# Up projection of a gated ConvFFN: eight block products in place of a plain product, or seven by Strassen's scheme

## The chip, the cores and the metric

The kernel runs on one core of one Trainium2 chip. The time is device microseconds (us) of one execution; the median of three runs stands for a kernel. TensorE, VectorE, ScalarE and GpSimd are written PE, DVE, ACT and POOL as in the profile; SP issues most of the DMAs.

## The reference

One layer of a diffusion backbone over 1024 latent and 128 context tokens (1152 in all), width 1024. The change lies in the second half, the gated ConvFFN:

```
h = modulate(layer_norm(x), sh2, sc2)              # 1152 x 1024
a, g = split(h @ w_up, 2)                          # w_up: 1024 x 5632, D_FF = 2816
g = depthwise_conv_3x3(g on the 16 x 64 grid) + b_dw   # context rows: centre row of the taps only
ffn = (gelu(g) * a) @ w_down                       # 2816 x 1024
x = layer_norm(ALPHA * x + g2 * ffn, ln2_g, ln2_b)
```

## The kernel before

**Split numbers.** Every large product is done in a reduced format of 32 bits (fp32r) with both operands split into a high and a low part: `hi` is a rounded copy made by ACT, `lo = full - hi` is a subtraction (tensor_tensor, two SBUF inputs) by POOL or DVE. A product is three matmuls: hi x hi, hi x lo, lo x hi.

**Up projection.** D_FF is cut into FT = 22 tiles of 128 columns. The stationary operand is a 128x128 block of w_up, the moving operand is h2hi or h2lo (features on partitions, tokens along the free axis). A tile has four units: gate columns, lower and upper half of the 1024 features (q = 0, 1), then value columns (q = 2, 3). A unit is 3 groups of 384 tokens x 4 blocks x 3 matmuls = 36 matmuls of 384 columns, so a tile is 144. Banks 0 to 2 collect the gate, banks 3 to 5 the value, 7 serves small products. Tile 0 is done together with the last normalisations (`first_group`, L1090), tiles 1 to 21 in loops (`up_tile`, L1126).

**The other engines in a tile.** SP loads four 128x512 blocks of w_up into `raw` (each as soon as the `lo` of the block before it in that slot is formed) and in 16 of the tiles a block of w_ada. ACT makes four `whi`, copies the gate out of PSUM to `gs` (L1535) and applies gelu (L1541). POOL makes four `wlo` (L1598 is the line of its helper for all subtractions). DVE does the depthwise convolution into `acc`: a scaled copy (L2303), eight shifted multiply-adds (L2307, scalar_tensor_tensor with `gs` and `acc` as inputs, up to 1008 columns each), two for the context (L2311, 127 columns), each waiting for the one before; in 16 tiles two multiply-adds of w_ada (L2297); and at the tile's end u = acc * value, the value read from PSUM (L2319). `u` (22 tiles x 1152 tokens) stays in SBUF.

**Down projection.** For three groups of 384 tokens and 22 feature tiles, u is the stationary operand and two 128x512 halves of w_down the moving one: 18 matmuls of 512 columns for each feature tile (L1151 to L1153). ACT and DVE make the hi and lo of w_down and of u; for the first four units and first four u tiles POOL does the lo.

The order on each engine is written out by hand; semaphores count units (`pe_unit`), hi parts (`whi_ready`) and lo parts (`wlo_pool`, `wlo_dve`). The order of ACT within a tile before is:

```
hi(q=0) ; hi(q=1) ; wait conv_ready(i-1) ; gs <- PSUM ; hi(q=2) ; hi(q=3) ; wait conv_ready(i) ; gelu(i)
```

Of the kernel before, what the change touches and what calls it, by code (L numbers as in the profile page):

```python
# [10 lines left out]
P = 128  # L11
DM = 1024
# [26 lines left out]
U_DOWN = U_UP + FT * 4  # L39
U_END = U_DOWN + NG * FT * 2  # L40
GU = 2 * FT
DRING = 8
USRING = 4
# [17 lines left out]
NTAP = 9  # L61
DIR = 64
# [43 lines left out]
def layer(nc, x_prompt, x_sample, c, state_C, state_n, state_m, c_ctx, w_ada, b_ada, w_in, b_gates,  # L106
          w_qk_conv, hn_g, w_pool, pool_scale, w_out, ln1_g, ln1_b, w_up, w_dw, b_dw, w_down,
          ln2_g, ln2_b, inv_count, y_prompt, y_sample, new_C, new_n, new_m, scan_rows, gate_rows, pool_out, x1_rows):
    with ExitStack() as stack, nc.allow_non_contiguous_dma(reason="normaliser column of the state, stabiliser rows"):
# [121 lines left out]
        u = place("u", [P, FT, T], u_at)  # L231
        top[0] = u_at + 4 * FT * T
        gs = place("gs", [P, T])
        acc = place("acc", [P, T])
        ushi = place("ushi", [P, 2, GN], dt=F32R)
        uslo = place("uslo", [P, 2, GN], dt=F32R)
        assert top[0] <= nc.sbuf_usable_end, (top[0], nc.sbuf_usable_end)

        adaw2 = place("adaw2", [P, AC], u_at + 4 * (FT - 4) * T)
        aacc2 = place("aacc2", [P, N_ADA3, 2, AC], u_at + 4 * (FT - 4) * T + 4 * AC)  # L240
        top[0] = M0
        zt = place("zt", [P, 4, DM])
# [98 lines left out]

        def chain(engine, semaphore):
# [49 lines left out]
        def lo_ready(n):  # L392
# [46 lines left out]
        def _(sp):  # L439
# [167 lines left out]

            load_up(None, 0)
# [6 lines left out]
            for tile in range(1, 1 + N_ADA3 * KT):  # L615
                blk, k = divmod(tile - 1, KT)
                if tile > 1:
                    load_up(tile, P * tile)
                sp.wait_ge(ada3_used, tile)
                sp.dma_start(adaw2[:, :], w_ada[0, k * P:(k + 1) * P, 5 * DM + blk * AC:5 * DM + (blk + 1) * AC]  # L620
                             ).then_inc(ada3_in, 16)
            with sp.Fori(N_ADA3 * KT, FT - 1) as tile:
                load_up(tile + 1, P * tile + P)
            sp.wait_ge(growT_ready, 3)
            sp.dma_start(gate_rows, growT2[:, :]).then_inc(gate_out, 16)

            def load_down(q, row, free, count):
                sp.wait_ge(free, count)
                sp.dma_start(raw[:, q, :], w_down[0, bass.ds(row, P), (q % 2) * UC:(q % 2 + 1) * UC]).then_inc(raw_in[q], 16)

# [11 lines left out]
            for g in range(NG):  # L642
                peeled = 8 if g == 0 else 0
                for r in range(peeled):
                    load_down(r % 4, r // 2 * P, *lo_ready(U_DOWN + r - RAWN))
                for first, last in ((2, 4), (4, 6), (6, 8), (8, FT // 2)) if g == 0 else ((0, 5), (5, 6), (6, 8), (8, FT // 2)):
                    with sp.Fori(first, last) as pair:
                        for q in range(4):
                            free, count = lo_ready(U_DOWN + g * GU + 8 + q)
                            load_down(q, pair * (2 * P) + q // 2 * P, free, 4 * pair + (count - 8 - RAWN))  # L650
# [33 lines left out]
        def _(pe):  # L684
# [37 lines left out]
            def acc_cols(bank, col, acc):  # L722

                for b in range(AB):
                    for w in both:
                        last = mm(ps[:, bank, col + 2 * b:col + 2 * b + 2], acc[:, w, b * P:(b + 1) * P], pick[:, w, :],  # L726
# [3 lines left out]
            def ada1_acc_cols(a):  # L730
# [4 lines left out]
                acc_cols(7, 2 * ACC_BLOCKS[a] * AB, (aacc0, aacc)[a]).then_inc(pe_ada, 1)  # L735
# [14 lines left out]
            def ada2_cols(j):  # L750

                pe.wait_ge(ada_used, 4 * (j + 1))
                acc_cols(6, 2 * (4 + j) * AB, aacc).then_inc(pe_ada, 1)
# [360 lines left out]
            def up_tile(i):  # L1114
                for q in range(4):
                    ready, count = lo_ready(U_UP + q)
                    pe.wait_ge(ready, 4 * i + count)
                    if q == 0:
                        pe.wait_ge(g_out, i)
                    if q == 2:  # L1120
                        pe.wait_ge(u_ready, i)
# [17 lines left out]
            nc.tensor.transpose(ps[0:2 * KT, 7, 0:P], adaT[:, A_G2:A_G2 + KT, :].rearrange("p k w -> p (k w)"), ident[:, :]
                                ).then_inc(pe_grows, 1)  # L1140
            with pe.Fori(FT - 3, FT) as i:
                up_tile(i)
# [12 lines left out]
            for g in range(NG):  # L1155
                n0, kt0 = U_DOWN + g * GU, g * FT
                if g == 0:

                    for i in range(GT):
                        if i == 1:  # L1160
                            pe.wait_ge(g_out, FT)
                        if i == 2:
                            pe.wait_ge(u_ready, FT)
# [61 lines left out]
        def _(act):  # L1225
# [297 lines left out]
            def up_tile(i, first=False, last_tile=False):  # L1523
                if first:
                    act.wait_ge(pe_unit, U_UP + 2)
                    fn(gs[:, :].rearrange("p (g n) -> p g n", g=NG), ps[:, 0:3, 0:GN], ACT.Copy).then_inc(g_out, 1)
                for q in (2, 3) if first else range(4):

                    m = q + 2
                    act.wait_ge(raw_in[m % 4], 16 * i + 16 * (U_UP // 4 + 1 + m // 4))  # L1530
                    act.wait_ge(pe_unit, U_UP + 2 if first else 4 * i + (U_UP + q + 1))
                    fn(whi[:, m % 2, :], raw[:, m % 4, :], ACT.Copy).then_inc(whi_ready, 1)  # L1532
                    if q == 1:
                        act.wait_ge(conv_ready, i)
                        fn(gs[:, :].rearrange("p (g n) -> p g n", g=NG), ps[:, 0:3, 0:GN], ACT.Copy).then_inc(g_out, 1)  # L1535
                if not last_tile:
                    gelu(i)

            def gelu(i):
                act.wait_ge(conv_ready, 1 * i + 1)  # L1540
                fn(acc[:, :], acc[:, :], ACT.Gelu_apprx_tanh, bias=taps[:, NTAP:NTAP + 1]).then_inc(gelu_ready, 1)  # L1541

            up_tile(0, first=True)
            with act.Fori(1, FT - 3) as i:
# [919 lines left out]
```

## Time and profile before

| | |
|---|---|
| median of 3 runs | 1445.71 us (1441.9 to 1447.19) |
| profiled execution | 1444.76 us, span 1443.0 us |
| PE busy | 1353.7 us, 94% |
| DVE, ACT, POOL busy | 941.1 us (65%), 475.2 us (33%), 384.6 us (27%) |
| up projection after tile 0 | about 619.8 to 1151.1 us of the span |
| down projection | about 1155 to 1429 us |

The span is from the first to the last instruction. A matmul's duration in the profile includes its latency, and matmuls overlap; the pace of a stream is the distance from one start to the next. A duration of DVE or POOL includes what it waits inside the instruction.

### The profile page before, as it was taken

How to read it: one execution, taken by the hardware profiler on the slowest of the kernel's cores; microseconds unless marked ns; L12 is line 12 of the kernel's file. 1: busy time of each engine (PE TensorE's matmuls, PEld its weight loads, DVE VectorE, ACT ScalarE, POOL GpSimd, SP SyncE). 2: the span in 40 equal slices, each digit the busy share in tenths (PEclk: the TensorE clock that was granted, in tenths of full speed). 3: DMA queues.
4: the chain of work that ended last, by engine and by line, in shares of the span. 5: the costliest groups of instructions: out<-in, count | busy, mean ns of one | idle time of the engine just before them, and what ended most of it. 6: DMA issues, size and time to landing. Idle time of an engine off the chain costs nothing.

```text
span 1443.0 us, 20320 instructions
## 1 busy us (share of the span) xinstructions
PE 1353.7 (94%) x7391; PEld 1250.5 (87%) x7391; DVE 941.1 (65%) x1430; ACT 475.2 (33%) x809; POOL 384.6 (27%) x283
## 2 busy tenths in 40 slices
PE   5899999799987899999999999999999999999995
PEld 3689899689986778899999999999999988788784
DVE  7566669664576788676766657575564754764846
ACT  5432123425446544522121211112111244343440
POOL 1002998224242211322222223232222310000000
PEclk9899999999999999999999999999999999999998
DMA  9432322462324622111111111111111165273551
GB/s 339 123 88 81 84 66 72 153 179 77 89 76 183 203 89 87 61 52 51 58 51 51 51 58 51 50 52 51 37 44 44 37 212 189 88 250 99 183 175 50
DMA packets 137723, 145.49 MB, mean 101 GB/s; under 512 B 8423, under 2 KB 99651, under 8 KB 137411
## 3 DMA queue, kind: packets, MB, share of 16 engines
q1 hardware_dynamic: 137182, 139.97, 30.8%
q0 software_dynamic: 288, 4.72, 0.8%
q8 instruction: 34, 0.56, 0.2%
q14 instruction: 22, 0.18, 0.0%
q10 hardware_dynamic: 197, 0.06, 0.0%
HBM read 129.90 MB, written 14.82 MB: 100 GB/s over the span
## 4 chain that ended last, share of the span: by engine, by line
PE 77%; DVE 12%; issue 4%; ACT 3%; DMA 3%; POOL 1%; SPq 0%; DVEq 0%; POOLq 0%; ACTq 0%
PE ps L1126 36%; PE ps L815 10%; PE ps L1151 6%; PE ps L1153 6%; PE ps L1152 6%; DVE qk L2005 2%; DVE aacc L2023 2%; PE ps L767 2%; DMA adaw<-in_w_ada 1%; PE ps L1035 1%; PE ps L1037 1%; PE ps L1036 1%; PE ps L726 1%; PE ps L1090 1%; PE ps L707 1%
## 5 line engine op out<-in xcount | busy, mean ns | idle before, releaser
L1126 PE MATMUL ps<-h2hi,whi 128*128 128x384 f32 x1008 | 337.7, 335 | 1.5 <-POOL wlo L1598 1.5
L1126 PE MATMUL ps<-h2lo,whi 128*128 128x384 f32 x1008 | 337.5, 335 | 0.0
L1126 PE MATMUL ps<-h2hi,wlo 128*128 128x384 f32 x1008 | 337.4, 335 | 0.0
L1598 POOL TENSOR_TENSOR wlo<-raw,whi 128x512 fp32r<-128x512 f32 x103 | 172.9, 1680 | 432.3 <-ACT whi L1532 401.8
L2307 DVE SCALAR_TENSOR_TENSOR acc<-gs,taps,acc 128x945 f32<-128x945 f32 (+2 forms) x176 | 237.1, 1347 | 6.2
L1126 PEld LDWEIGHTS ps<-h2hi,whi 128*128 128x128 f32 x1008 | 189.7, 188 | 2.0 <-POOL wlo L1598 1.9
L1126 PEld LDWEIGHTS ps<-h2hi,wlo 128*128 128x128 f32 x1008 | 189.8, 188 | 0.0
L1126 PEld LDWEIGHTS ps<-h2lo,whi 128*128 128x128 f32 x1008 | 189.7, 188 | 0.0
L1532 ACT ACTIVATE whi<-raw 128x512 fp32r<-128x512 f32 x86 | 54.1, 632 | 365.7 <-PE ps L1126 365.7
L815 PE MATMUL ps<-h1hi,whi 128*128 128x384 f32 x432 | 155.3, 359 | 0.0
L815 PE MATMUL ps<-h1lo,whi 128*128 128x384 f32 x432 | 147.5, 341 | 0.0
L815 PE MATMUL ps<-h1hi,wlo 128*128 128x384 f32 x432 | 147.4, 341 | 0.0
L1746 POOL TENSOR_TENSOR rstd<-mv,neghalf 128x1 f32<-128x1 f32 x27 | 25.1, 928 | 346.7 <-DVE mv L2204 338.7
L1151 PE MATMUL ps<-dhi,ushi 128*128 128x512 f32 x294 | 114.8, 390 | 0.8 <-DVE uslo L2378 0.8
L1152 PE MATMUL ps<-dlo,ushi 128*128 128x512 f32 x294 | 114.6, 390 | 0.0
L1153 PE MATMUL ps<-dhi,uslo 128*128 128x512 f32 x294 | 114.6, 390 | 0.0
L2373 DVE TENSOR_TENSOR dlo<-raw,dhi 128x512 fp32r<-128x512 f32 x96 | 67.0, 710 | 65.7 <-ACT dhi L1584 64.3
L2301 DVE COPY taps<-dwc 128x9 f32 (+1 forms) x22 | 5.2, 236 | 148.7 <-ACT gs L1535 142.9
L2023 DVE SCALAR_TENSOR_TENSOR aacc<-adaw,colv,aacc 128x512 f32<-128x512 f32 x84 | 85.2, 1054 | 2.7 <-DMA adaw<-in_w_ada 2.0
L815 PEld LDWEIGHTS ps<-h1hi,whi 128*128 128x128 f32 x432 | 83.5, 193 | 2.2 <-issue 0.5
L815 PEld LDWEIGHTS ps<-h1lo,whi 128*128 128x128 f32 x432 | 83.5, 193 | 1.9 <-issue 0.6
L815 PEld LDWEIGHTS ps<-h1hi,wlo 128*128 128x128 f32 x432 | 83.2, 193 | 0.0
(323 smaller groups left out, 2313.7 us busy)
## 6 DMA issues: line engine op xcount, KB each, us to landing
raw<-in_w_down SPq DMA_DIRECT2D x132, 256.0 KB, 2.8
raw<-in_w_up SPq DMA_DIRECT2D x88, 256.0 KB, 2.9
adaw<-in_w_ada SPq DMA_DIRECT2D x24, 512.0 KB, 4.0
raw<-in_w_in SPq DMA_DIRECT2D x40, 256.0 KB, 4.2
adaw<-in_w_ada SPq DMA_DIRECT2D x8, 1024.0 KB, 10.7
Dm<-scan_rows SPq DMA_DIRECT2D x18, 256.0 KB, 4.8
zt<-x_rows SPq DMA_DIRECT2D x9, 512.0 KB, 5.3
xt<-in_x_sample SPq DMA_DIRECT2D x8, 512.0 KB, 4.8
```

Source lines behind the costliest of these rows:

```text
L767: last = mm(ps[:, 3 * tile + g, 0:GN], a[:, n % 2, k * P:(k + 1) * P], b[:, kk, grp(g)], start=(kk == 0 and a is whi and b is h1hi), stop= ...
L815: last = mm(ps[:, bank, 0:GN], a[:, n % 2, k * P:(k + 1) * P], b[:, kk, grp(g)], start=(kk == 0 and a is whi and b is h1hi), stop=(kk == K ...
L1126: last = mm(ps[:, 3 * (q // 2) + g, 0:GN], a[:, q % 2, k * P:(k + 1) * P], b[:, kk, grp(g)], start=(kk == 0 and a is whi and b is h2hi), s ...
L1151: mm(out, hi_u[:, tok], hi_w, start=start, stop=False)
L1152: mm(out, hi_u[:, tok], lo_w, start=False, stop=False)
L1153: return mm(out, lo_u[:, tok], hi_w, start=False, stop=stop)
L1532: fn(whi[:, m % 2, :], raw[:, m % 4, :], ACT.Copy).then_inc(whi_ready, 1)
L1598: return nc.gpsimd.tensor_tensor(out, full, hi_part.bitcast(F32), ALU.subtract)
L2005: last = stt(dst[:, o], src[:, i_], w[a], dst[:, o], ALU.mult, ALU.add)
L2023: last = stt(out, src, s_col, out, ALU.mult, ALU.add)
L2307: step(stt(lat3[1][:, ro, co], lat3[0][:, ri, ci], taps[:, tap:tap + 1], lat3[1][:, ro, co], ALU.mult, ALU.add), 3 + m)
L2373: tt(lo_w, raw[:, m, :], hi_w.bitcast(F32), ALU.subtract).then_inc(wlo_dve, 1)
```

## The change

Two tiles (0 and 1) stay plain. For the other 20, w_up's tile is seen as a 2x2 matrix of blocks (gate or value columns by lower or upper features) and h2 as a 2x2 matrix (lower or upper features by first or second 576 tokens), and their product is formed by Strassen's scheme in Winograd's form: seven products in place of eight, with sums before and after.

- **Tokens, once:** DVE forms four sums T0 to T3 of quarters of h2 (`t_sum`, 4 x 576 = 2304 columns, ten instructions); ACT makes `thi` (`t_hi`), POOL three of the `tlo` (`t_lo`) and DVE one.
- **Weights, in every tile:** POOL forms four sums of blocks (`s_sum`, 128x512) and the low parts of all seven operands (`s_low`); ACT makes seven hi parts (`s_hi`). hi and lo have a ring of four slots. The fourth raw block gets a second buffer.
- **PE, in every tile:** seven products of 2 x 4 x 3 = 24 matmuls of 288 columns, 168 in place of 144. They go to three pairs of banks PA (products 0, 3), PB (2, 4, 6), PC (1, 5).
- **Sums of products:** ACT copies PA after product 0 into PB (`x1_copied`), where product 2 then accumulates, PC after product 1 to `val`, PB after product 2 to `x2`; DVE adds PB to `val` after product 4 (`c22_added`, needed by product 6) and `x2` to PC after product 5 (`c12_added`, needed by the next tile's product 1).
- **Convolution:** the scaled copy moves from DVE to ACT (`acc_init`), after `c12_added`; the other steps of tile i run on DVE in the frame of tile i+1 (`gs`, `acc` and `val` have two buffers). u = acc * val now reads SBUF only.
- **u:** no room is left for u in SBUF. SP writes each u tile to memory (590 KB, `store_u`) and in the down projection reads it back in blocks of 128x384 (`load_u`, two buffers).
- **Down:** POOL does the lo of the first ten units and first five u tiles.

```diff
-            def up_tile(i):
-                for q in range(4):
...
-                    for g in range(NG):
-                        for k in range(KT // 2):
...
+            def seven(b, jj):
+                j, done = N_BODY * b, jj + 1
+                for n, (bank, (b_hi, b_lo), _) in enumerate(PRODUCTS):
+                    pe.wait_ge(wlo_pool, s_lo(b, jj, n))
+                    if n == 0:
+                        pe.wait_ge(g_out, j + (N_PLAIN + jj))
+                    elif n == 1:
+                        pe.wait_ge(val_copied, V_0 + N_PLAIN)
+                        pe.wait_ge(c12_added, j + (A_0 + jj))
+                    elif n == 2:
+                        pe.wait_ge(x1_copied, j + (X_0 + done))
+                    elif n == 4:
+                        pe.wait_ge(x2_copied, j + (X_0 + done))
+                    elif n == 5:
+                        pe.wait_ge(x5_copied, j + (C_0 + done))
+                    elif n == 6:
+                        pe.wait_ge(c22_added, j + (C_0 + done))
...
+                    for c_ in range(2):
+                        for k in range(KH):
...
+                            mm(out, hi_w[:, ks], b_hi[:, k, cols], start=(n < 2 and k == 0), stop=False, skip_group_check=True)
+                            mm(out, hi_w[:, ks], b_lo[:, k, cols], start=False, stop=False, skip_group_check=True)
+                            last = mm(out, lo_w[:, ks], b_hi[:, k, cols], start=False, stop=(k == KH - 1),
+                                      skip_group_check=True)
...
# ACT, one tile
+            def seven(b, jj, end=False):
+                formed(b, jj, 0)
+                act.wait_ge(val_copied, j + (V_0 + N_PLAIN + jj))
+                fn(ps[:, PB:PB + 2, 0:TC], ps[:, PA:PA + 2, 0:TC], ACT.Copy).then_inc(x1_copied, 1)
+                s_hi(b, jj, 4)
...
+                s_hi(b, jj, 5)
...
+                s_hi(b, jj, 6)
+                formed(b, jj, 3)
+                act.wait_ge(conv_ready, j + (N_PLAIN + jj - 1))
+                fn(halves(gs[:, par, first]), ps[:, PA:PA + 2, 0:TC], ACT.Copy).then_inc(g_out, 1)
+                    next_hi(b, jj, 0)
+                gelu(j + (N_PLAIN + jj - 1), 1 - par)
+                    next_hi(b, jj, 1)
+                    next_hi(b, jj, 2)
+                act.wait_ge(c12_added, j + (A_0 + jj + 1))
+                act.wait_ge(u_out[par], 8 * j + (UO_0 + 16 * ((N_PLAIN + jj) // 2)))
+                acc_init(j + (N_PLAIN + jj), par)
+                formed(b, jj, 6)
+                fn(halves(val[:, par, first]), ps[:, PB:PB + 2, 0:TC], ACT.Copy).then_inc(val_copied, 1)
+                    next_hi(b, jj, 3)
...
# ACT, before the loop (from tile 1's gate on)
+            gelu(0, 0)
+            act.wait_ge(g_out, 2)
+            acc_init(1, 1)
+            t_hi(3)
+            act.wait_ge(pe_unit, U_S - 1)
+            s_hi(0, 0, 0)
...
+            for n in range(1, 4):
+                s_hi(0, 0, n)
+            t_hi(2)
...
# POOL, one tile: low parts 4, 5, 6, then for the next tile sum 0, low 0, ... sum 3, low 3
+            def ahead(b, jj):
+                for n in range(4):
+                    s_sum(b, jj, n)
+                    s_low(b, jj, n)
...
# POOL, before the loop
+            lo(U_UP + 4)
+            lo(U_UP + 5)
+            t_lo(0)
+            lo(U_UP + 6)
+            lo(U_UP + 7)
+            t_lo(1)
+            s_sum(0, 0, 0)
+            s_low(0, 0, 0)
+            s_sum(0, 0, 1)
+            s_low(0, 0, 1)
+            t_lo(3)
+            s_sum(0, 0, 2)
+            s_low(0, 0, 2)
...
# DVE
+            def seven(b, jj, blk=None):
+                j, par = N_BODY * b, jj % 2
+                i = j + (N_PLAIN + jj)
+                conv(j + (N_PLAIN + jj - 1), 1 - par)
+                if blk is not None:
+                    ada3(b, jj, blk)
+                dve.wait_ge(pe_unit, s_unit(b, jj, 4) + 1)
+                dve.wait_ge(x5_copied, j + (C_0 + jj + 1))
+                c22 = two(val[:, par, second])
+                tt(c22, c22, ps[:, PB:PB + 2, 0:TC], ALU.add).then_inc(c22_added, 1)
+                u_make(j + (N_PLAIN + jj - 1), 1 - par)
+                load_taps(i)
+                dve.wait_ge(pe_unit, s_unit(b, jj, 5) + 1)
+                dve.wait_ge(x2_copied, j + (X_0 + jj + 1))
+                tt(two(gs[:, par, second]), two(x2[:, :]), ps[:, PC:PC + 2, 0:TC], ALU.add).then_inc(c12_added, 1)
+
+            load_taps(0)
+            dve.wait_ge(h2lo_ready, NT)
+            t_sum(0)
+            t_sum(1)
+            t_sum(3)
+            conv(0, 0)
+            t_sum(2)
+            u_make(0, 0)
```

## Rows read from the trace of the kernel before

**Rows 1.** The page: busy shares, slices with PE's clock, shares of the chain
```profile
PE 1353.7 (94%) x7391; PEld 1250.5 (87%) x7391; DVE 941.1 (65%) x1430; ACT 475.2 (33%) x809; POOL 384.6 (27%) x283
PEclk9899999999999999999999999999999999999998
PE 77%; DVE 12%; issue 4%; ACT 3%; DMA 3%; POOL 1%; SPq 0%; DVEq 0%; POOLq 0%; ACTq 0%
```

**Rows 2.** Chain in order of time (start, us, what), the up projection and its end
```profile
342.50 1.79 PE ps L905 x16
...
619.24 2.19 POOL wlo L1598
...
1152.06 1.86 POOL wlo L1598
```

**Rows 3.** Busy time by window: us, each engine's busy (instructions), clock, DMA share, GB/s
```profile
634.00:1021.00 387.00, 386.99 (x2232) 386.99 (x2233) 258.13 (x285) 72.86 (x92) 108.96 (x62) 1.00 0.18 55
...
1160.00:1200.00 40.00, 40.00 (x178) 33.11 (x177) 20.65 (x33) 18.21 (x33) 1.27 (x1) 1.00 0.65 207
```

**Rows 4.** Timeline of PE in the down projection: start, duration, 15 starts apart in all
```profile
1239.75 0.39 PE L1151 MATMUL ps<-dhi,ushi 128*128 128x512 f32 x1
...
1242.93 0.39 PE L1153 MATMUL ps<-dhi,uslo 128*128 128x512 f32 x1
```

**Rows 5.** Timeline of one tile, POOL and DVE: start, duration, instruction
```profile
709.91 1.29 POOL L1598 TENSOR_TENSOR wlo<-raw,whi 128x512 fp32r<-128x512 f32 x1 [4.46 <-ACT whi L1532]
712.18 10.94 DVE L2307 SCALAR_TENSOR_TENSOR acc<-gs,taps,acc 128x945 f32<-128x945 f32 x8
716.16 2.17 POOL L1598 TENSOR_TENSOR wlo<-raw,whi 128x512 fp32r<-128x512 f32 x1 [4.95 <-ACT whi L1532]
717.21 2.13 DVE L2307 SCALAR_TENSOR_TENSOR acc<-gs,taps,acc 128x960 f32<-128x960 f32 x1
...
723.15 1.65 DVE L2311 SCALAR_TENSOR_TENSOR acc<-gs,taps,acc 128x127 f32<-128x127 f32 x2
```

**Rows 6.** Durations (min/median/max ns) by line: POOL's subtraction, the steps of the convolution
```profile
L1598 POOL TENSOR_TENSOR wlo<-raw,whi x103: 1264/1773/2247, 249.5 to 1152.1; 128x512 fp32r<-128x512 f32 x103
...
L2307 DVE SCALAR_TENSOR_TENSOR acc<-gs,taps,acc x176: 1201/1218/2181, 618.2 to 1151.6; 128x945 f32<-128x945 f32 x88, 128x1008 f32<-128x1008 f32 x44, 128x960 f32<-128x960 f32 x44
...
L2311 DVE SCALAR_TENSOR_TENSOR acc<-gs,taps,acc x44: 350/353/1267, 630.1 to 1154.1; 128x127 f32<-128x127 f32 x44
```

**Rows 7.** Timeline elsewhere: a wide POOL subtraction beside DVE, and DVE reading PSUM
```profile
493.73 1.28 DVE L2142 TENSOR_TENSOR wo_s<-raw,wo_s 128x512 fp32r<-128x512 f32 x2
495.40 3.59 POOL L1598 TENSOR_TENSOR mixlo<-qk,mixhi 128x1536 fp32r<-128x1536 f32 x1 [2.54 <-ACT mixhi L1436]
495.88 3.66 DVE L2142 TENSOR_TENSOR wo_s<-raw,wo_s 128x512 fp32r<-128x512 f32 x1 [0.26 <-ACT wo_s L1430]
...
1155.89 2.53 POOL L1598 TENSOR_TENSOR dlo<-raw,dhi 128x512 fp32r<-128x512 f32 x2
1156.39 1.35 DVE L2319 TENSOR_TENSOR u<-acc,ps 128x1152 f32<-128x1152 f32 x1 [1.32 <-ACT acc L1541]
```

**Rows 8.** Groups of the up projection: count, busy us, mean ns, idle before
```profile
L2297 DVE SCALAR_TENSOR_TENSOR aacc<-adaw,cpair,aacc 128x512 f32<-128x512 f32 x32 | 22.6, 749 | 0.6
L1541 ACT ACTIVATE acc<-acc,taps 128x1152 f32<-128x1152 f32 x21 | 26.5, 1260 | 66.1 <-DVE acc L2311 66.1
L1535 ACT ACTIVATE gs<-ps 128x1152 f32<-128x1152 f32 x21 | 23.4, 1116 | 0.0
L1532 ACT ACTIVATE whi<-raw 128x512 fp32r<-128x512 f32 x85 | 53.5, 632 | 360.1 <-PE ps L1126 360.1
```

**Rows 9.** Timeline around the end of tile 0: start, duration, instruction, idle before
```profile
610.01 1.22 DVE L2238 TENSOR_TENSOR h2lo<-h2f,h2hi 128x1024 fp32r<-128x1024 f32 x1 [6.81 <-ACT h2hi L1508]
615.78 1.13 ACT L1526 ACTIVATE gs<-ps 128x1152 f32<-128x1152 f32 x1 [5.80 <-PE ps L1090]
```

**Rows 10.** Timeline of PE at the start of the down projection
```profile
1155.07 0.47 PE L1151 MATMUL ps<-whi,ushi 128*128 128x512 f32 x1 [3.81 <-POOL uslo L1598]
...
1155.76 0.63 PE L1153 MATMUL ps<-whi,uslo 128*128 128x512 f32 x1
```

**Rows 11.** DMA issues: count, KB each, median us to landing
```profile
raw<-in_w_up SPq DMA_DIRECT2D x88, 256.0 KB, 2.9
...
x_rows<-yt SPq DMA_DIRECT2D x7, 512.0 KB, 2.6
```

More of the change, by code:

```diff
@@ L38 @@
 U_UP = U_OUT + KT * 2
-U_DOWN = U_UP + FT * 4
+N_PLAIN = 2
+U_S = U_UP + 4 * N_PLAIN
+N_PROD = 7
+N_BODY = 4
+U_DOWN = U_S + N_PROD * (FT - N_PLAIN)
+BODIES = (FT - N_PLAIN) // N_BODY
+assert BODIES * N_BODY == FT - N_PLAIN and U_UP % 4 == 0 and U_DOWN % 4 == 0
+TH = T // 2
+TC = TH // 2
 U_END = U_DOWN + NG * FT * 2
@@ L1139, in _ @@
[L1139 to L1142, printed above, removed]
+            for jj in range(N_BODY):
+                if jj == N_BODY - 2:
+                    pe.wait_ge(ada_b, 2)
+                    nc.tensor.transpose(ps[0:2 * KT, 7, 0:P], adaT[:, A_G2:A_G2 + KT, :].rearrange("p k w -> p (k w)"),
+                                        ident[:, :]).then_inc(pe_grows, 1)
+                seven(BODIES - 1, jj)
@@ L1521, in _ @@
             modulate2(NT - 1)
[L1523 to L1544, printed above, removed]
-                up_tile(i)
-            act.wait_ge(pe_grows, 3)
-            fn(growT2[:, :], ps[0:2 * KT, 7, 0:P], ACT.Copy).then_inc(growT_ready, 1)
-            with act.Fori(FT - 3, FT - 1) as i:
-                up_tile(i)
@@ new lines, in acc_init, with plain_hi, t_hi @@
+            def acc_init(i, par):
+                act.wait_ge(conv_step, N_STEP * i + 1)
+                fn(acc[:, par, :], gs[:, par, :], ACT.Copy, scale=taps[:, 4:5]).then_inc(acc_begun, 1)
+            def plain_hi(n, free):
+                raw_wait(act, n)
+                act.wait_ge(pe_unit, free)
+                fn(whi[:, n % 2, :], raw[:, n % 4, :], ACT.Copy).then_inc(whi_ready, 1)
+            def t_hi(q):
+                act.wait_ge(t_ready, T_0 + T_ORDER.index(q) + 1)
+                fn(thi[:, q, :, :], tf[:, q, :, :], ACT.Copy).then_inc(thi_ready, 1)
@@ L1569, in _ @@
+            t_hi(2)
+            with act.Fori(0, BODIES - 1) as b:
+                for jj in range(N_BODY):
+                    seven(b, jj)
+            for jj in range(N_BODY):
+                if jj == N_BODY - 1:
+                    act.wait_ge(pe_grows, 3)
+                    fn(growT2[:, :], ps[0:2 * KT, 7, 0:P], ACT.Copy).then_inc(growT_ready, 1)
+                seven(BODIES - 1, jj, jj == N_BODY - 1)
             for r in range(4, 8):
-                down_hi(U_DOWN + r, r % 4)
-            act.wait_ge(u_ready, FT)
+                down_hi(r, U_DOWN)
+                if r % 2:
+                    us_hi(0, r // 2)
@@ new lines, in _ @@
+            last.then_inc(ada3_used, 1)
+            for blk in range(N_ADA3):
+                with dve.Fori(2 * blk, 2 * blk + 2) as b:
+                    for jj in range(N_BODY):
+                        seven(b, jj, blk)
+            for jj in range(N_BODY):
+                seven(BODIES - 1, jj)
+                if jj == 0:
+                    dve.wait_ge(pe_ada, N_ADA1 + N_ADA2 + 1)
+                    tt(adaT[:, A_G2:6 * KT, :], ps[:, 7, 0:2 * KT].rearrange("p (b w) -> p b w", w=2),
+                       bc(colv[:, V_BADA + A_G2:V_BADA + 6 * KT].unsqueeze(2), [P, KT, 2]), ALU.add).then_inc(ada_b, 1)
```

491 lines of the change are left out of this document (361 added, 130 removed).

## The prediction

> **What bounds the kernel now.** The page first: PE is busy 94% of the span and the chain of waits is 77% PE [rows 1]. The windows then show the stage that changes: in 387.0 us of the up projection PE is never idle and starts 2232 matmuls of 384 columns, 173.4 ns apart, at clock 1.00, while DVE is busy for 258 us of it and POOL for 109 [rows 3]. A tile is 144 x 0.1734 = 24.97 us, and the chain of waits leaves PE only around this stage, for a POOL subtraction before it and one after it [rows 2]. So PE's work here is time, and what DVE and POOL do is hidden. The reader should keep their shares in mind, because the change takes from PE and gives to them. What they do to each other shows only in single instructions [rows 5 to 7].
>
> **PE, per tile.** I need the pace of 288 columns, a width the trace lacks. 384 columns take 173.4 ns; 512 take 3.18 us / 14 = 227 ns [rows 4]; the slope is 0.42 ns a column, which is 2.4 GHz. Carried on to 288 it gives 133 ns. Bounds: sixteen matmuls of 128 columns take 1.79 us, 112 ns each [rows 2], so not below that; and 173 if a shorter matmul bought nothing, which the slope speaks against. 168 x 0.1334 = 22.41 us: 2.56 us less per tile, 51 us over 20 tiles. The Trainium skill (TensorE: Matmul & The Clock Gate, Back-to-back issue gap) gives N/2.4 + 2.5 ns for a matmul alone, 122.5 ns at 288, hence 20.6 us a tile; at 384 its 162.5 is below the row's 173.4.
>
> **POOL against DVE.** A POOL subtraction of 128x512 takes 1.29 us when DVE rests and 2.17 us beside the convolution, and then the DVE step that follows takes 2.13 in place of 1.22 [rows 5, 6]. Beside a subtraction of 1536 columns (3.59 us) one DVE subtraction takes 3.66 us in place of 0.64 (half of 1.28): it waits for all of it [rows 7]. So instructions of the two that each read two SBUF tensors exclude each other: POOL waits for the step in progress, and then costs DVE 2.13 - 1.22 = 0.91 us. A DVE instruction with one input in PSUM is free of this: 1.35 us for 1152 columns beside POOL's undisturbed 2 x 1.27 [rows 7]. The Trainium skill says the same of the interfaces (GPSIMD Engine Reference, Specifications: shared, with contention where DVE has two SBUF inputs); by that rule the change is limited there, and the rows above give the size.
>
> **DVE, per tile of the new scheme, alone.** Eight steps 10.94 - 0.91 = 10.0 us, two short ones 0.8 with their gaps [rows 5, 6]; w_ada 2 x 0.75 and two tiny copies, 1.7 [rows 8]; two sums with PSUM, 576 columns, each about 0.75 by half of 1.35 plus its start [rows 7], 1.6 with waits; u 1.4; taps 0.4. Then DVE is idle while ACT makes the scaled copy, 1.3 us by gelu's 1.26 for the same shape [rows 8], since the next convolution waits for it and it waits for DVE's last sum. Sum 17.2 us. The saved scaled copy is already left out.
>
> **POOL's eleven instructions** (4 sums, 7 low parts; before: 4). Those that don't delay DVE must fall where DVE has no instruction with two SBUF inputs: 1.3 + 1.6 + 0.4 + 0.3 us = 3.6 us, room for three or four. Seven or eight cost 0.91 to 0.93 each: T = 17.2 + 6.5 to 7.4 = 23.7 to 24.6 us. Following the order by hand (low 4, 5, 6 wait for ACT's hi after products 0, 1, 2; low 1 and 2 for gelu, which ACT makes first) sum 3, low 3 to 6, sum 0, low 0 and half of sum 1 fall into the convolution: **24.4 us**, and about 23.0 in the four tiles without w_ada. PE then waits about 2 us each time for `c22_added` before product 6. DMA is not in this sum: blocks land in 2.9 us and 512 KB leave in 2.6 [rows 11], with half a tile to spare. POOL alone, always alternating with long steps, needs 11 x 2.15 = 23.7, so it is just not the bound.
>
> **The start.** Before, tile 0 ends at about 619.8 and tile 1 follows. DVE is free from 611.3 [rows 9]: a 2304-column sum is 2.55 us (1024 columns take 1.22 [rows 9]). T0 ends at 619.0, T1 at about 625, T3 at 636, three POOL holds included. The first low part of tile 1 comes behind the scaled copy on ACT and a 2.5 us hold of DVE: PE waits to 622.7. `t_lo` is 5.4 us (3.59 x 1.5 [rows 7]) and PE waits again, to 637.1, for the third unit, which ends with the fourth at 649.6. Now the long wait: ACT's first gelu stands in its queue ahead of `s_hi` of product 0, and waits for the convolution of tile 0, which DVE starts only at 636.9 and, with three POOL holds (one of 5 us), ends at 654.2. Then 1.3 + 1.2 + 2.1 (`t_hi`, 1.4 x 1.5) + 0.6 on ACT, a DVE hold, the low part: product 0 starts at 663. Product 2 waits for the third `t_lo`: 677. Product 5 ends at 690, but `c22_added` stands behind the last sums, four memsets (2 us) and convolution 1 (16.4 with POOL's holds): product 6 of the first new tile starts at 695.5. Without any wait it would be 619.8 + 25.0 + 6 x 3.2 = 664. The start loses 31 us; if nothing excluded anything it would lose 6.
>
> **Sum.** 695.5 + 15 x 24.4 + 4 x 23.0 + 3.2 = 1156.7 for the end of the up projection; before it is 1151.1. **The end:** before, PE waits 3.8 us and then runs nine matmuls at half clock (starts up to 0.43 us apart, against 0.227), 1.8 us more [rows 10]. After, POOL has 15 instructions in a row beside the last convolution, about 6 us for each u tile where PE needs 4.1, for three or four tiles: 7 to 8 us lost, 2 more than before. **The rest of down:** a u block of 192 KB every 4.1 us beside 512 KB, on DMA engines that are 65% busy at the worst [rows 3], fetched two u tiles ahead (8 us against about 3): nothing. If each came late by 0.3 us it would cost 20. So 5.6 + 2 = 7.6 us more: span 1451, execution (1.8 us around the span) 1452.4. The median stands 0.95 us above the profiled execution: **1453 us**. The 51 us of PE turn into waiting: 20 tiles save 0.6 to 2 us each, 13 us or so, and the start costs more.
>
> **Rivals.** (A) The forecast: the pair DVE and POOL is the bound, 1437 to 1468, chance 0.55. (B) PE stays the bound: the holds fall into DVE's gaps or cost less, T = 22.4 to 22.6. For it: DVE 17.2 and POOL 14.2 (11 x 1.29) are each below 22.4. Against it: every stretched row above. Start loss about 6 to 12, product 6 at 670 to 676, + 19 x 22.5 + 3.2: 1101 to 1107, and w_ada's small matmuls no longer hidden, 5: 1443 - 51 + 5 + 6, about 1400 to 1412. Chance 0.17; it decides if the holds in a tile sum to under 5.2 us. (C) Slower by more than forecast: POOL waits a full step each time and its lateness reaches PE's low parts, T = 25.4, start 5 worse: 19 x 1.0 to 1.4 + 5, 1475 to 1485. For it: 23.7 us of 24.4 is no slack. Chance 0.17. (D) u read back late in the down projection, 66 blocks x 0.3 us: 1473. For it: it stands in SP's queue behind the weights; against it: the prefetch of 8 us. Chance 0.08. (E) 288 columns no faster than 384: 29.1 us a tile, 1530. Chance 0.03, by the slope.
>
> **How the numbers follow.** A measurement can tell 0.5% (7 us). The likeliest case alone gives 1437 to 1468: T 0.7 lower in 19 tiles is -13 us and a start 10 better, 0.3 higher and the start 8 worse +14. The range 1420 to 1475 leaves out most of B, half of C and E. Faster by over 0.5%: B and a fifth of A, 0.29. Within: 0.28, the middle of A. Slower: the rest, 0.43.
>
> **What the profile after would show.** Starts of 288-column matmuls 133 ns apart; POOL's mean near 1.9 us and the convolution steps' near 1.8; PE idle some 2 us per tile before product 6, released by a DVE sum; PE idle some 13 us before product 0 of the first new tile, and again before its products 2 and 6; down's pace 227 ns. I am wrong if the period of the tiles is at 22.5 us, if PE's idle time names POOL's low parts or ACT's copies, or if the down projection grows by over 5 us.

## The result, and the profile after

The changed kernel takes 1470.74 us (median; 1468.26 to 1476.64), the kernel before 1445.75: ratio 1.0183, interval 1.0147 to 1.0219. It is slower by 1.8%, 25.0 us, and 18 us above the forecast of 1453: inside its range of 1420 to 1475, but above 1468, the upper end that the forecast gave its likeliest case. The profiled span is 1466.5 us (before 1443.0).

The page after, to be held against [rows 1]: busy time of each engine, then slices of one fortieth of the span, 36.7 us each.

```profile
PE 1318.1 (90%) x7871; PEld 1213.1 (83%) x7871; DVE 1113.7 (76%) x1455; ACT 580.8 (40%) x977; POOL 663.3 (45%) x433
...
PE   5898999789986999966899999898999989999996
...
DVE  7556579464576887797999999999978975764856
...
POOL 1004997313441212257777777777768760000000
...
PE 42%; DVE 6%; issue 6%; POOL 2%; ACT 1%; POOLq 0%; DVEq 0%; ACTq 0%
```

PE has lost 35.6 us of work and its share has fallen from 94 to 90%; DVE has gained 172.6 us and POOL 278.7. In the new tiles, from the twentieth slice to the thirty-second, DVE stands mostly at 9 and POOL at 7: that is where to look. The chain's share of PE fell from 77 to 42%, and "issue" rose to 6%, which names no engine; the waits by line are more telling. PE's waits from 600 us on (total us, times, longest):

```profile
PE ps L1307 <- issue: 33.3, 16, 5.6
PE ps L1307 <- POOL wlo L1868: 17.5, 1, 17.5
PE ps L1275 <- POOL wlo L1868: 4.6, 2, 4.4
PE ps L1335 <- POOL us1lo L1868: 3.8, 1, 3.8
PE ps L1307 <- POOL xlo L1868: 3.3, 1, 3.3
```

The waits named "issue" are sixteen, one in each tile with w_ada work, together 33.3 us: 5.6 before product 6 of the first new tile, in the others 27.7 / 15 = 1.8 us. One wait of 17.5 us is the start. Their releaser is read from the timeline of one tile, DVE first (start, duration, instruction, idle before):

```profile
725.17 0.74 DVE L2689 TENSOR_TENSOR val<-val,ps 128x576 f32<-128x576 f32 x1
725.84 1.76 DVE L2662 TENSOR_TENSOR acc<-acc,val 128x1152 f32<-128x1152 f32 x1
727.52 1.25 DVE L2656 COPY taps<-dwc 128x9 f32 x1
728.69 0.14 DVE L2657 COPY taps<-colv 128x1 f32 x1
728.75 0.74 DVE L2694 TENSOR_TENSOR gs<-x,ps 128x576 f32<-128x576 f32 x1
730.90 14.74 DVE L2645 SCALAR_TENSOR_TENSOR acc<-gs,taps,acc 128x945 f32<-128x945 f32 x8 [1.41 <-ACT acc L1719]
745.68 2.57 DVE L2648 SCALAR_TENSOR_TENSOR acc<-gs,taps,acc 128x127 f32<-128x127 f32 x2
...
748.40 1.41 DVE L2673 SCALAR_TENSOR_TENSOR aacc<-adaw,cpair,aacc 128x512 f32<-128x512 f32 x2
749.74 0.74 DVE L2689 TENSOR_TENSOR val<-val,ps 128x576 f32<-128x576 f32 x1
```

Then PE in the same microseconds:

```profile
750.58 0.37 PE L1307 MATMUL ps<-thi,whi 128*128 128x288 f32 x1 [2.07 <-issue]
```

DVE has no gap but 1.41 us (for ACT's scaled copy). The sum that signals `c22_added` starts 24.57 us after the one before it and ends at 750.48; PE starts product 6 0.1 us later, after a wait of 2.07 us. So the loop that sets the period is DVE's own queue, one turn of convolution, w_ada, sum, u, taps, sum, and PE hangs on it at one point. From the first such sum, at 700.39, to the sixteenth, at 1073.33, the mean period is 24.86 us.

By window, as in [rows 3], the steady stretch and the rest of the kernel behind the up projection:

```profile
730.00:1070.00 340.00, 314.89 (x2310) 312.28 (x2309) 315.36 (x256) 127.89 (x193) 257.14 (x150) 0.98 0.24 77
1170.00:1466.00 296.00, 275.71 (x1215) 226.98 (x1213) 194.04 (x275) 114.45 (x200) 31.25 (x23) 0.98 0.60 199
```

In the first PE is idle for 25 us of 340. In the second the DMA share is 0.60, against 0.65 at the worst before, and down's pace is as before:

```profile
1239.82 0.39 PE L1337 MATMUL ps<-dhi,uslo 128*128 128x512 f32 x1
...
1242.09 0.39 PE L1335 MATMUL ps<-dhi,ushi 128*128 128x512 f32 x1
```

Ten matmuls from start to start in 2.27 us, 227 ns each. From the start of the up projection's last matmul to the end of the span it is 1466.5 - 1173.4 = 293.1 us, before 1443.0 - 1150.9 = 292.1. The readback of u costs nothing that can be seen.

### The profile page after: what moved, and what is told of

The parts are those of the page before. It is cut to its first block, busy times and chain, and to the rows that moved or that the text cites. A ratio compares the mean times of both kernels' runs of the same rounds, so it can differ in the third digit from the quotient of the medians.

```text
span 1466.5 us, 22280 instructions
## 1 busy us (share of the span) xinstructions
PE 1318.1 (90%) x7871; PEld 1213.1 (83%) x7871; DVE 1113.7 (76%) x1455; ACT 580.8 (40%) x977; POOL 663.3 (45%) x433
## 4 chain that ended last, share of the span: by engine, by line
PE 42%; DVE 6%; issue 6%; POOL 2%; ACT 1%; POOLq 0%; DVEq 0%; ACTq 0%
PE ps L1307 9%; PE ps L1309 8%; PE ps L1308 8%; PE ps L1335 5%; PE ps L1337 5%; PE ps L1336 5%; DVE acc L2645 3%; POOL wsum L2077 1%; DVE zt L2741 0%; DVE zb L2739 0%; POOL tlo L1868 0%; POOL xlo L1868 0%; DVE acc L2648 0%; DVE taps L2656 0%; POOL wlo L1868 0%
## 5 line engine op out<-in xcount | busy, mean ns | idle before, releaser
L2645 DVE SCALAR_TENSOR_TENSOR acc<-gs,taps,acc 128x945 f32<-128x945 f32 (+2 forms) x176 | 323.8, 1840 | 33.8 <-ACT acc L1719 28.4
L1868 POOL TENSOR_TENSOR wlo<-raw,whi 128x512 fp32r<-128x512 f32 x50 | 84.5, 1693 | 85.9 <-ACT whi L1738 34.1
L1307 PE MATMUL ps<-thi,xhi 128*128 128x288 f32 x320 | 97.2, 304 | 20.2 <-issue 16.9
L1307 PE MATMUL ps<-thi,whi 128*128 128x288 f32 x320 | 96.8, 303 | 16.5 <-issue 16.5
L1309 PE MATMUL ps<-thi,wlo 128*128 128x288 f32 x320 | 96.5, 302 | 0.0
L1308 PE MATMUL ps<-tlo,whi 128*128 128x288 f32 x320 | 96.4, 301 | 0.0
L1309 PE MATMUL ps<-thi,xlo 128*128 128x288 f32 x320 | 96.3, 301 | 0.0
L1308 PE MATMUL ps<-tlo,xhi 128*128 128x288 f32 x320 | 96.3, 301 | 0.0
L1307 PE MATMUL ps<-h2hi,whi 128*128 128x288 f32 x240 | 73.3, 305 | 17.5 <-POOL wlo L1868 17.5
L1868 POOL TENSOR_TENSOR xlo<-wsum,xhi 128x512 fp32r<-128x512 f32 x40 | 63.6, 1591 | 34.8 <-ACT xhi L1738 34.6
L1307 PEld LDWEIGHTS ps<-thi,whi 128*128 128x128 f32 x320 | 62.1, 194 | 18.2 <-issue 18.1
```

Of the source, the lines that this page charges most:

```text
L1307: mm(out, hi_w[:, ks], b_hi[:, k, cols], start=(n < 2 and k == 0), stop=False, skip_group_check=True)
L1308: mm(out, hi_w[:, ks], b_lo[:, k, cols], start=False, stop=False, skip_group_check=True)
L1309: last = mm(out, lo_w[:, ks], b_hi[:, k, cols], start=False, stop=(k == KH - 1), skip_group_check=True)
L1868: return nc.gpsimd.tensor_tensor(out, full, hi_part.bitcast(F32), ALU.subtract)
L2645: step(stt(a3[:, ro, co], g3[:, ri, ci], taps[:, tap:tap + 1], a3[:, ro, co], ALU.mult, ALU.add), 2 + m)
```

## The experiments

Times are medians beside runs of the kernel before. "First sum" is the start of the first `c22_added` sum (700.39 us after), "period" the mean over the fifteen tiles behind it (24.86). A "hold" is the time that a DVE instruction takes longer because an instruction of POOL is in progress, 0.91 us for a long step of the convolution [rows 5, 6].

**1. Only the order at the start.** The forecast's long wait at the start had grown: ACT's copy for tile 1 waited 7.87 us for DVE's `load_taps(1)`, with the first new weights behind it in ACT's queue.

```diff
 # ACT, before the loop
-            gelu(0, 0)
-            act.wait_ge(g_out, 2)
-            acc_init(1, 1)
             t_hi(3)
 # ACT, first new tile, after s_hi(0, 0, 4)
+                    gelu(0, 0)
+                    acc_init(1, 1)
 # DVE
-            conv(0, 0)
             t_sum(2)
+            conv(0, 0)
```

> Only the start of the new scheme is reordered: ACT makes the gelu of tile 0 and the scaled copy of tile 1 after product 0's copy and the hi part of product 4, and DVE forms T2 before the convolution of tile 0. Theory 1 (the order on ACT holds product 0 back): PE's wait of some 19 us before product 0 falls to a few, the first c22_added comes at about 690 in place of 700.4 us, the execution takes 10 to 12 us less than the changed kernel (about 1460). Rival (POOL's wide subtractions set the start whatever ACT does): the waits only move, the gain is under 3 us.

Measured 1467.25 us, ratio 1.0146 [1.0112, 1.018]. First sum at 700.21. DVE's T sums began 3.4 us later in this execution (614.53 against 611.15), so the stretch from them to the first sum shrank from 89.2 to 85.7 us: 3.6 us gained, between what the theory and the rival expected. PE's wait before product 0 did fall from 17.5 to 2.4 us, but its wait before product 6 rose from 5.6 to 11.1. ACT's order alone was not it: POOL, which had been at rest from 647.6 to 667.4 us, now worked beside DVE. The eight long steps of convolution 0 took 21.13 us where they had taken 17.64, with seven subtractions or sums and a `t_lo` of 6.0 us of POOL's beside them, and T2's three instructions took 14.5 us where they had taken 7.7.

**2. The tap copies to ACT.** After the change DVE's copy of nine taps takes 1.25 us beside POOL (timeline above); with POOL at rest it takes 0.17.

```diff
 # ACT, acc_init
+                if not begin:
+                    act.wait_ge(conv_ready, 1 * i)
+                    act.wait_ge(gelu_ready, 1 * i)
+                fn(taps[:, 0:NTAP], dwc[:, :].rearrange("p (t f) -> p t f", f=FT)[:, :, bass.ds(i, 1)].rearrange("p t f -> p (t f)"), ACT.Copy)
+                fn(taps[:, NTAP:NTAP + 1], colv[:, bass.ds(i + V_BDW, 1)], ACT.Copy).then_inc(conv_step, 1)
 # DVE, seven
-                load_taps(i)
```

> The copies of the nine taps and the bias (1.25 + 0.14 us on DVE in each tile, 0.24 + 0.14 when nothing holds them) go from DVE to ACT, ahead of the scaled copy. Theory 1 (DVE together with POOL's holds is the period, 24.9 us): the period falls by 0.4 to 1.4 us, less what ACT now adds in front of the scaled copy (0.3); over 19 tiles 5 to 20 us less, about 1460. Theory 2 (the handshakes between PE and ACT are the period): no gain, or 0.3 us a tile more.

Measured 1466.02 us, 1.0131 [1.0098, 1.0164]; period 24.88. Nothing gained per tile. In the groups of lines of 730 to 1070 us the hold is found again, in the convolution (mean 1821 to 1929 ns a step):

```profile
L2645 DVE SCALAR_TENSOR_TENSOR acc<-gs,taps,acc 128x945 f32<-128x945 f32 (+2 forms) x112 | 203.9, 1821 | 23.7 <-ACT acc L1719 20.3
```

```profile
L2650 DVE SCALAR_TENSOR_TENSOR acc<-gs,taps,acc 128x945 f32<-128x945 f32 (+2 forms) x112 | 216.0, 1929 | 29.1 <-ACT acc L1724 25.6
```

0.86 us more in eight steps, and 0.4 us a tile more of waiting for ACT, eat the 1.25 us.

**3. Two more POOL subtractions in each tile**, into a buffer that nobody reads.

```diff
+            def extra(b, jj, k, n):
+                sub_hi(dump[:, :], thi[:, 0, 0, 0:UC].bitcast(F32), thi[:, 0, 1, 0:UC]).then_inc(dumped, 1)
...
                     for n in range(4, N_PROD):
                         s_low(b, jj, n)
+                        if n >= 5:
+                            extra(b, jj, n - 5, n)
```

> POOL gets two more subtractions of 128x512 in each of 16 tiles, behind the low parts of products 5 and 6, that write to a tile nobody reads. POOL has about 6 us of idle time per tile. Theory 1 (each POOL instruction costs DVE its hold): the period of these tiles rises by 2 x 0.9 us, to 26.7, the time by about 29 us to 1500. Theory 2 (PE's and ACT's handshakes): POOL's idle time hides them, no change. Theory 3 (POOL's own length is the bound): 2 x 1.3 to 2.2 us a tile, 42 to 70 us.

Measured 1492.0 us (two executions), 1.0316 [1.0277, 1.0356]; period 26.29: 0.71 us more for each added subtraction. The direction holds, the size is below the expected 0.9. The added instructions themselves stand beside the convolution (mean 2119 ns against 1.29 us at rest), and others move: the multiply-adds of w_ada take 1438 ns against 869 after the change, u takes 1760 against 2059.

```profile
L1870 POOL TENSOR_TENSOR dump<-thi 128x512 fp32r<-128x512 f32 x26 | 55.1, 2119 | 0.0
...
L2683 DVE SCALAR_TENSOR_TENSOR aacc<-adaw,cpair,aacc 128x512 f32<-128x512 f32 x25 | 35.0, 1438 | 0.5
```

Why it comes to 0.71 and not to a whole hold is not shown.

**4. The four sums on 32 of 512 columns.** POOL still issues eleven instructions, four of them short. The other 480 columns of each sum are left out, and the products read what stood there.

```diff
-                tt(wsum[:, q, :], *args).then_inc(wsum_ready, 1)
+                if narrow:
+                    args = (args[0][:, 0:NARROW], args[1][:, 0:NARROW], args[2])
+                    tt(wsum[:, q, 0:NARROW], *args).then_inc(wsum_ready, 1)
+                else:
+                    tt(wsum[:, q, :], *args).then_inc(wsum_ready, 1)
```

> The four sums of weight blocks are formed on 32 of 512 columns only (full width for the first new tile), so the products read stale sums; nothing else changes, and all waits are kept. Theory 1: four holds of 0.9 us shrink to about 0.1, the period falls from 24.9 to PE's 22.4 to 22.8 and the time by 40 to 45 us to about 1427. Theory 2: no change, under 5 us.

Measured 1427.76 us (two executions), 0.9872 [0.9836, 0.9909]; period 22.31. This is what theory 1 expected.

**5. Half the convolution.** Four of the eight long steps on one row of the grid instead of all (so most of four taps is left out); POOL untouched.

```diff
+                    if m % 2:
+                        ro, ri = slice(ro.start, ro.start + 1), slice(ri.start, ri.start + 1)
```

> Four of the eight large steps of the convolution run on one grid row (64 columns or fewer) in place of 15 or 16; the result lacks these taps elsewhere. POOL keeps its eleven instructions. Theory 1 (DVE with POOL's holds is the period): DVE has 4.5 us less, the period falls to PE's 22.3 us as with thin sums, the time by about 45 us to 1425. Theory 3 (POOL's own length and its waits): POOL's eleven are unchanged, 24 us or more a tile stay.

Measured 1416.59 us, a single execution, so without an interval; period 22.12, and 22.26 in each tile behind the first. The windows of experiments 4 and 5:

```profile
730.00:1070.00 340.00, 340.00 (x2562) 340.00 (x2561) 303.93 (x284) 143.61 (x210) 208.41 (x166) 0.99 0.27 83
```

```profile
730.00:1070.00 340.00, 340.00 (x2561) 340.00 (x2561) 238.15 (x279) 142.91 (x211) 259.48 (x167) 0.99 0.25 83
```

PE is busy without a gap in both. In experiment 5 POOL has as much to do as after the change, and DVE now waits for PE in each tile:

```profile
DVE val L2691 <- PE ps L1309: 72.2, 15, 13.0
```

Relief on either side, POOL's or DVE's, removes the same loss. Neither engine alone was the bound: the two together were. And 168 matmuls of 288 columns take 22.26 to 22.31 us, 132.5 to 132.8 ns each.

**6. Three more low parts of T on DVE**, with experiment 1's order, so that POOL has less to do at the start.

```diff
             t_sum(0)
             t_sum(1)
+            t_low(0, tlo_pool)
             t_sum(3)
             t_sum(2)
+            t_low(1, tlo_pool)
+            t_low(3, tlo_pool)
+            t_low(2, tlo_dve)
             conv(0, 0)
```

> On top of the reordered start: the three wide low parts of T0, T1, T3 (2304 columns) go from POOL to DVE. Theory 1 also for the start (DVE and POOL exclude each other, so the sum of their work counts, which is why reordering ACT alone gave 4 us): a POOL instruction that holds DVE for 4.9 us is replaced by 2.6 us on DVE, three times 2.3 = 7 us off the stretch from the first T sum to the first c22_added (85.7 us with the reordered start), about 10 us off the changed kernel. Rival (PE's and ACT's handshakes set the start): adding 7.7 us to DVE gains nothing or costs.

Measured 1459.42 us, 1.0099 [1.0072, 1.0126]. First sum at 691.06, 80.7 us after the T sums began (89.2 after the change, 85.7 in experiment 1). That is 5.0 of the 7 us expected: the start responds to less collision more than to order.

**7. The accumulators of w_ada in PSUM**, so that DVE's two multiply-adds read one SBUF input each, which [rows 7] show free of the hold.

```diff
-                    out = aacc2[blk][w][:, :]
+                    out = ps[:, 6 + w, :]
```

> Only the two w_ada accumulators of a tile move from SBUF to PSUM banks 6 and 7 (one copy out per block of 8 tiles), so that these two DVE multiply-adds have one input in SBUF. If a DVE instruction with a PSUM input is free of the exclusion, POOL's instruction beside them no longer waits or holds: 0.7 to 1.2 us a tile in 16 tiles, 10 to 18 us less than the changed kernel. If PSUM makes no difference: 0, or 2 us more for the copies.

Measured 1469.72 us, 1.0145 [1.0114, 1.0177]; period 24.87. The two multiply-adds did become free, 752 ns each against 869:

```profile
L2664 DVE TENSOR_TENSOR acc<-acc,val 128x1152 f32<-128x1152 f32 x13 | 28.6, 2199 | 0.0
...
L2675 DVE SCALAR_TENSOR_TENSOR ps<-adaw,cpair,ps 128x512 f32<-128x512 f32 x26 | 18.4, 752 | 0.5
```

but u = acc * val took 2199 ns against 2059 after the change, the convolution step 1847 against 1821, and the evacuation of the accumulators behind the sixteenth tile cost 30.6 us from sum to sum where it had been 26.85.

**8. Experiments 2, 6 and 7 together**, the taps ahead of ACT's wait for `c12_added`.

> Reordered start, low parts of T on DVE, w_ada accumulators in PSUM, and the taps copied by ACT ahead of its wait for c12_added (in the second experiment they stood behind it, in the chain DVE-ACT-DVE, and bought nothing). By theory 1: 10 + 10 to 18 + 0.4 to 1 us for 19 tiles = 28 to 47 us less than the changed kernel: 1424 to 1443, 1435 likeliest, which is below the kernel before (1447) by 0.3 to 1.5%. If the period is not DVE with POOL, it stays above the kernel before.

Measured 1453.62 us, 1.0059 [1.0039, 1.0078]; first sum at 694.91, period 24.38. The expected time was missed: of about 1.5 us of relief in each tile (the tap copy's 1.25, the multiply-adds' 2 x 0.12), 0.48 arrived.

**9. The w_ada product on PE.** It is left whole, as one product of 2 x 512 in a free bank between products 5 and 6; DVE loses both multiply-adds.

```diff
 # PE, before product 6
+                        pe.wait_ge(ada3_step, j + (jj + 1))
+                        mm(ps[0:2, 6 + blk, :], cpair[:, :], adaw2[:, :], start=False, stop=True,
+                           skip_group_check=True).then_inc(ada3_used, 1)
 # DVE, ada3
-                for w in both:
-                    out = aacc2[blk][w][:, :]
-                    last = stt(out, adaw2[:, :], cpair[:, w:w + 1], out, ALU.mult, ALU.add)
```

> The changed kernel, with the w_ada product taken off VectorE: in each of 16 tiles TensorE makes one matrix product of 2 x 512 (128 deep) into PSUM between products 5 and 6, in place of VectorE's two 128x512 multiply-adds (0.87 us each). If what sets the period of 24.86 us is the sum of the two-SBUF-input instructions of VectorE and GpSimd together (experiments 3 to 8), 1.75 us less of them brings the period to 23.1 to 23.5 us, the mean of the four tiles that have no w_ada work (23.1), and the kernel to 1442 to 1450 us. If it is where GpSimd's instructions fall, the period stays at 24.9 as with the accumulators in PSUM (24.87), and the time at 1467 to 1473. If TensorE's own wait between products 5 and 6 were the only loss, the added matrix product (0.9 to 1.2 us) would not show in either case.

Measured 1454.5 us, 1.0066 [1.0048, 1.0084]. Period (1059.17 - 694.13) / 15 = 24.34: less than after the change, as the budget says, but 0.52 us less, not 1.4 to 1.8. DVE and POOL in 730 to 1070 us:

```profile
730.00:1070.00 340.00, 327.91 (x2377) 312.93 (x2376) 307.30 (x239) 129.62 (x196) 300.51 (x155) 1.00 0.24 79
```

```profile
L2654 DVE SCALAR_TENSOR_TENSOR acc<-gs,taps,acc 128x945 f32<-128x945 f32 (+2 forms) x113 | 230.2, 2037 | 23.8 <-ACT acc L1728 20.3
...
L2671 DVE TENSOR_TENSOR acc<-acc,val 128x1152 f32<-128x1152 f32 x14 | 19.0, 1358 | 7.8 <-ACT acc L1724 7.8
L2665 DVE COPY taps<-dwc 128x9 f32 x14 | 17.7, 1265 | 0.0
```

A convolution step is now 2037 ns on average, and 2.13 is a step with a hold [rows 5]: nearly every step has one. POOL is busy 300.5 of 340 us, where it was 257.1. POOL's eleven instructions at its mean of 1.94 us, 21.3 us, and its waits for ACT, 2.8 us a tile, fill the period. That is close to the forecast's "POOL alone, always alternating", 23.7 us. This reading is argued from the busy shares; no run isolates it. PE's wait names DVE, 0.9 us a tile at its added product:

```profile
PE ps L1287 <- DVE cpair L2677: 12.1, 14, 1.2
```

**10. Experiment 9 with the new start of 6 and the taps on ACT.**

> The w_ada product on TensorE, and with it the reordered start with three more low parts of T on VectorE, and the tap copies on ScalarE. If the joint budget sets the period, 24.38 us of the combined kernel of experiment 8 less about 1.4 us gives 22.8 to 23.3 us, close to TensorE's 22.3 plus its added product of about 1 us; the first c22 at 692 to 695 us; the kernel takes 1428 to 1438 us and is faster than the kernel before by about 1 per cent. If placement sets it, it stays at 1450 to 1455.

Measured 1435.05 us (1431.64 to 1436.23), 0.9924 [0.991, 0.9938]: this version is faster than both kernels, than the kernel before by 0.8%. The time is the expected one. First sum at 688.33, earlier than expected, period (1038.72 - 688.33) / 15 = 23.36, just above the 22.8 to 23.3 expected. The window, and PE's added product:

```profile
730.00:1070.00 340.00, 340.00 (x2478) 325.50 (x2477) 301.61 (x220) 142.43 (x234) 273.33 (x162) 1.00 0.25 81
```

```profile
L1287 PE MATMUL ps<-adaw,cpair x28: 591/592/593, 737.4 to 1042.1; 128*2 128x512 f32 x28
```

PE has no gap any more: 23.36 is its 22.31 and 1.05 for the added product, which runs as two instructions. Against the changed kernel the spans differ by 36.6 us: 12.1 up to the first sum, 22.5 in fifteen tiles, 3.3 in the last four, 1.3 given back behind them.

## Why the prediction was right, and where its sizes were off

**PE's pace.** Forecast 133 ns and 22.41 us a tile. Shown by experiments 4 and 5: 132.5 to 132.8 ns, 22.26 to 22.31 us. The line through 384 and 512 columns could be carried on to 288.

**The pair DVE and POOL is the bound, PE waits for `c22_added`.** Right, rival A. It isn't POOL's length alone (experiment 5: POOL untouched, loss gone), nor DVE's (experiment 4), and a dose of POOL work that nobody waits for lengthens the period (3). The rule of the Trainium skill (GPSIMD Engine Reference, Specifications: SBUF interfaces shared with VectorE, contention with DVE instructions in a 2-port perf mode or with two SBUF inputs) agrees with the trace in its second condition: u, with two SBUF inputs, took 2059 ns on average against 1.35 us with POOL at rest (at 661.95), and c22's sum, with one in PSUM, 744. Its first condition may be that of the held copy of nine taps below, which has one SBUF input; no trace here shows a mode.

**T, the period with w_ada.** Forecast 24.4, measured 24.86: 7 us over fifteen tiles. As far as the rows tell, the term that was mis-sized is the list of what DVE does free of holds. The copy of nine taps was in it at 0.24 us, as part of 0.4; it takes 1.25 beside POOL. So POOL had one place fewer, and 24.86 - 17.2 = 7.7 us of holds stand where 7.2 were forecast (24.4 - 17.2). The place of the holds was off too: the forecast put all of them into the convolution, whose eight long steps took 8 x 1.82 = 14.6 us, 4.6 above the 10.0 undisturbed; the rest stands on the two short steps (2.2 us against 0.8), the taps' copy (1.0) and u (0.7). And POOL's mean was 1.71 us, not the 1.9 that the forecast named as a sign. That the copy is what lengthened the period is argued and not shown, and the remedy doesn't follow from it: with the copy gone from DVE the period was the same (2). There a hold that finds one instruction gone falls on others.

**The four tiles without w_ada.** Forecast 23.0 each, measured 96.1 us for four. The first holds a wait that was not in the sum: PE makes 32 small matmuls from DVE's accumulators at its start, and DVE's next sum waits 6.9 us for PE:

```profile
1077.42 4.04 PE L876 MATMUL ps<-pick,aacc 128*128 128x2 f32 x32
```

It is 26.85 us from sum to sum, the other three are 69.3 / 3 = 23.1. The forecast named these matmuls as "no longer hidden" for rival B only; they cost nearly as much in its own case: 4 us.

**The start.** Forecast for product 6 of the first new tile 695.5, for PE 701.2 in the trace: 5.7 us late, the largest error in one place. The steps up to 654 came out to 0.2 us (convolution 0 ended at 654.3, forecast 654.2). The next step failed: "1.3 + 1.2 + 2.1 + 0.6 on ACT" took the four as one run. ACT, after gelu:

```profile
654.42 1.25 ACT L1715 ACTIVATE acc<-acc,taps 128x1152 f32<-128x1152 f32 x1 [16.52 <-DVE acc L2648]
663.54 1.25 ACT L1719 ACTIVATE acc<-gs,taps 128x1152 f32<-128x1152 f32 x1 [7.87 <-DVE taps L2657]
664.70 2.11 ACT L1728 ACTIVATE thi<-tf 128x2304 fp32r<-128x2304 f32 x1
666.71 0.61 ACT L1738 ACTIVATE whi<-raw 128x512 fp32r<-128x512 f32 x1
```

The second needs tile 1's taps, which DVE loads only behind T2's three instructions and u. On POOL it comes out as the late low part of product 0, from which PE's 17.5 us come (product 0 starts at 668.8, forecast 663):

```profile
667.40 1.26 POOL L1868 TENSOR_TENSOR wlo<-raw,whi 128x512 fp32r<-128x512 f32 x1 [19.84 <-ACT whi L1738]
```

A semaphore of an instruction already costed was not followed back to its place in the queue of the other engine. But undoing it bought 3.6 us, not the 7.87 that ACT stood there (1): the holds were next. The way to the first sum shows it. It leads over DVE and not over product 0: DVE's low part of T2 waits for ACT's hi part, which stands in the same queue behind the copy for tile 1, and takes 5.50 us beside POOL's wide `t_lo` where it takes 2.55 alone (1), and convolution 1 takes 16.45 + 1.62 = 18.1 us where 16.4 were forecast:

```profile
673.12 5.50 DVE L2706 TENSOR_TENSOR tlo<-tf,thi 128x2304 fp32r<-128x2304 f32 x1 [9.68 <-ACT thi L1728]
678.68 2.11 DVE L2710 MEMSET aacc<- 128x512 f32 x4
680.72 16.45 DVE L2645 SCALAR_TENSOR_TENSOR acc<-gs,taps,acc 128x945 f32<-128x945 f32 x8
697.20 1.62 DVE L2648 SCALAR_TENSOR_TENSOR acc<-gs,taps,acc 128x127 f32<-128x127 f32 x2
```

**End and rest of down.** Forecast 2 us more and nothing; measured 1.0 more in all. Right; rival D is out.

**Summed up:** 5.7 for the start, 7 for fifteen tiles, 4 for the exit of w_ada, less 1 at the end, is 15.7; 1451 + 15.7 = 1466.7, and the span is 1466.5. The median lies another 2.4 us above the span and what lies around it (1470.7 against 1466.5 + 1.8), within the spread of the executions shown.

**How far the range was luck.** Every error but that at the end has the same sign, and together they put the time above case A's own 1437 to 1468. It lies inside 1420 to 1475 because the range was drawn wider for half of C. Of C, the slower version of the same mechanism, the trace has something: a period of 24.86, between A's 24.4 and C's 25.4, and a start 5.7 us worse where C has 5. The remark that 20 tiles save "13 us or so" doesn't follow from the forecast's own terms, 15 x 0.57 + 4 x 1.97 = 16.4 us for nineteen; nothing else is worked out from it.

**What stays open.** Why relief arrives in part: 0 us a tile in experiments 2 and 7, 0.5 in 8 and 9, the whole way to PE's bound only in 10. That holds move to the neighbour is seen in the rows; a rule for how many of POOL's eleven fall free was not found. What each part of experiment 10 is worth alone beside the product on PE was not tried. Where the T sums begin differs by up to 9 us between kernels (606.8 in experiment 9, 615.6 in experiment 2) in a stage that none of them changes; that spread is in every time above and is unexplained.

## What to carry to other kernels

When a change takes work from the bounding engine and gives it to two others, add those two up wherever their instructions exclude each other: here DVE's 17.2 and POOL's 14.2 us were each well below PE's 22.3, and their sum wasn't. Relief must cut the pair's total; here the period fell furthest when, on top of the other pieces, w_ada's product went to PE, which the change had relieved (24.38 in experiment 8, 23.36 in 10), and one piece at a time showed nothing (2, 7) until enough of it was gone (10). At the seam between the old order and the new, follow every semaphore of every instruction back to its place in the queue that signals it.

## What the runs showed of the hardware

- A one-input copy in SBUF can be held by POOL too: 128x9 takes 0.17 us with POOL at rest and 1.25 to 1.27 beside it; 128x1 copies stay at 0.14 to 0.15 in both (after the change at 797.42, 0.11 us into a sum of POOL's that took 1.35).
- Each added 128x512 POOL subtraction lengthened the period by 0.71 us, less than the 0.91 us of a hold.
- A DVE multiply-add of 128x512 whose accumulator lies in PSUM is not held: 752 ns (experiment 7), against 869 on average with both inputs in SBUF.
- After the wait before product 6 of the first new tile (5.6 us in PE's waits, 5.06 in the chain, which counts it from 696.18), PE's matmuls start 0.24 us apart for 3.7 us, at a granted clock of 0.50, the lower of the two levels (1.2 GHz), and then 0.13 apart at 1.00 (2.4 GHz): some 1.7 us more than the wait itself. After the wait of 2.07 us that ends at 750.58 they are 0.13 apart from the second on, at 1.00. The chain of waits after, in order of time (start, us, what):

```profile
696.18 5.06 issue
701.24 0.58 PE ps L1307
701.82 0.24 PE ps L1308
...
704.94 0.22 PE ps L1309
705.29 0.14 PE ps L1308
```
